# Moving 128 small on-chip copies of an S5 stage from GpSimd's DMA queue to SyncE's

## The chip, the cores and the metric

The program runs on one core of one Trainium2 chip. Its time is the device time of one execution in microseconds (us), from the runs; the profile is one of those executions, taken by the hardware profiler. Lower is better. Everything is float32.

## The reference

The model is a first block of two mixers (multi-head latent attention, then an S5 state-space mixer) and a second block (pooling and gating mixer, cross attention, convolutional feed-forward). The change touches only the S5 mixer. Its core, cut:

```python
def _s5_direction(u_ctx, u_lat, lam, dt, bmat, cmat):
    lam_bar = jnp.exp(lam * dt[:, None])
    b_bar = ((lam_bar - 1.0) / lam)[..., None] * bmat
    def step(h, u_chunk):
        bu = jnp.einsum('btgs,gps->btgp', u_chunk.astype(jnp.complex64), b_bar)
        _, xs = lax.associative_scan(_ssm_combine, (a, bu), axis=1)
        xs = xs + powers[None] * h[:, None]
        y = jnp.einsum('btgp,gsp->btgs', xs, cmat).real
        return xs[:, -1], y
...
for direction in range(2):       # forward, and the flipped sequence
    ...
    y_l, y_c = y_l + yl, y_c + yc
```

There are 128 groups of 16 channels with 64 complex states each, 256 context and 256 latent tokens, and two directions.

## The kernel before

The kernel is one program for all five engines, each with its instructions in a fixed, hand-written order, tied together by semaphores. The S5 mixer cuts time into chunks of L5 = 8 tokens. Within a chunk the output is a convolution of the inputs with a short response; between chunks a scan carries the states. The 128 groups are handled as 64 pairs, in NB5 = 16 blocks of BLK = 4 pairs. One block passes through these steps:

- `responses` (TensorE) multiplies tables of B and of C times powers of lambda into one bank: for each pair, 32 rows (2 groups of 16 channels) with the response at all 15 lags.
- `kfs` (ScalarE, line 1522) copies that bank to the tile `kf` in SBUF, in four copies, one for each pair. `kf` is a single buffer, so before it writes, `kfs(b)` waits until all copies out of it for block b-1 have landed (lines 1519 and 1520).
- `spread` (line 655) builds the block-Toeplitz matrix `t0`: for each of the 8 positions s in a chunk, the response is copied to 16 partitions at s*16, shifted by s. [...] For each s there are two such DMAs, one for the even group of the pair (rows 0 to 15 of `kf`), one for the odd group (rows 16 to 31). Each moves 16 partitions by 4 runs of 128 floats, 32 KB. The even ones are issued by SyncE (SP) in `spread`, the odd ones by GpSimd (POOL) in a loop at its end (line 2349). Both wait for `kf_set`, that is, for the four copies.
- `outputs` (TensorE, lines 1104 and 1112) waits for both halves of `t0`, multiplies the inputs with it, and adds the states' part. `tokens` (ScalarE, line 1532), `back` (TensorE, line 1123; ScalarE, line 1538) then carry the result on.
- beside it `tables`, `bmats` and `inputs` prepare the inputs of the scan, and `scan` (VectorE) runs it.

`t0` has two buffers, `kf` one. SP's queue also carries the loads from HBM of every block. Its order in the loop over b is: the table for B of block b+3 (line 641, 1 MB), `spread(b+1)`, the turns of block b+2 (line 647, 512 KB), B of block b+4 (line 650, 128 KB), and the table for C of block b+3 (line 644, 1 MB). All names in `arena` below are pieces of one tile: the profile shows a copy of `spread` as arena<-arena.

After the sixteenth block TensorE starts the next stage (line 1159) on the finished `yt`.

Of the kernel before, what the change touches and what calls it, by code (L numbers as in the profile page):

```python
# [13 lines left out]
P = 128  # L14
# [14 lines left out]
G5, CH5, ST5 = 128, 16, 64  # L29
L5 = 8  # L30
# [3 lines left out]
BLK = 4  # L34
NB5 = GP5 // BLK
# [110 lines left out]
def program(nc, a, out, spill_bc, spill_bt, spill_cp, spill_trig):  # L146
    ctx = ExitStack()
    with ctx:
# [3 lines left out]
        def sem(name):  # L152
            return ctx.enter_context(nc.semaphore(name))
# [137 lines left out]
        t0 = [c2(BLK, 2, P) for _ in range(2)]  # L291
# [6 lines left out]
        kf = c2(BLK, KW5)  # L298
# [139 lines left out]
        bmat_set = sem("bmat_set")  # L438
        kf_done = sem("kf_done")
        kf_set = sem("kf_set")  # L440
        t0_in = [sem(f"t0_even{i}_in") for i in range(2)]
        t0_odd_in = [sem(f"t0_odd{i}_in") for i in range(2)]
        ub_set = sem("ub_set")
        in_done = sem("in_done")
        decays_clear = sem("decays_clear")
# [5 lines left out]
        y_done = sem("y_done")  # L451
# [80 lines left out]
        def _(sp):  # L532
# [118 lines left out]

            def spread(b):
                for s in range(L5):
                    lo = (L5 - 1 - s) * CH5
                    sp.dma_start(t0[b % 2][s * CH5:(s + 1) * CH5, :, 0, :], kf[0:CH5, :, lo:lo + P]).then_inc(t0_in[b % 2], 16)  # L655

            sp.wait_ge(slot_done, ring_at["mla_out"] + 8)
            sp.wait_ge(h_ctx, 2 * KD)
# [20 lines left out]
            load_bt(2)  # L679
            sp.wait_ge(kf_set, BLK)  # L680
            spread(0)
            for b in range(2):
                sp.wait_ge(bbd_set, b + 1)
                load_b(b + 2)
            for b in range(NB5):
                if b + 3 < NB5:
                    sp.wait_ge(btt_done, 4 * (b + 2))
                    load_bt(b + 3)
                if b + 1 < NB5:
                    sp.wait_ge(kf_set, BLK * (b + 2))  # L690
                    if b >= 1:
                        sp.wait_ge(y_done, b)
                    spread(b + 1)
                if b + 2 < NB5:
                    sp.wait_ge(x5_set, 4 * (b + 1))
                    load_trig(b + 2)
                if b + 4 < NB5:
                    sp.wait_ge(bbd_set, b + 3)
                    load_b(b + 4)
                sp.wait_ge(y_done, b + 1)  # L700
                if b + 3 < NB5:
                    load_cp(b + 3)
                if b >= NB5 - 3 and b % 3:
                    s = 2 + (b % 3 - 1)
                    load((at + s) % NSLOT, rows8(wg, s % 2, s // 2 * E_BR))
# [38 lines left out]
        def _(pe):  # L744
# [351 lines left out]

            def outputs(b):

                pe.wait_ge(t0_in[b % 2], 128 * (b // 2 + 1))
                pe.wait_ge(t0_odd_in[b % 2], 128 * (b // 2 + 1))  # L1100
                pe.wait_ge(ytok_set, 2 * BLK * b)
                for q in range(BLK):
                    for g in range(2):
                        pe.matmul(psum[6 + g][q * NCL:(q + 1) * NCL, 0:P], ub[b % 2][:, q, g, NCL:NC5], t0[b % 2][:, q, g, :],
                                  start=True, stop=False)
                pe.wait_ge(x5_set, b * 4 + 4)
                for d in range(2):
                    for z, x in enumerate(x5[b % 2]):
                        for q in range(BLK):
                            for g in range(2):  # L1110
                                r = slice(g * ST5, (g + 1) * ST5)
                                mm = pe.matmul(psum[6 + g][q * NCL:(q + 1) * NCL, 0:P], x[r, d, q, :],
                                               cp[b % 3][r, z, d, q, :, :].rearrange("p i c -> p (i c)"),
                                               start=False, stop=(d == 1 and z == 1))
                mm.then_inc(y_done, 1)
# [19 lines left out]
            for b in range(NB5):  # L1135
                if b + 1 < NB5:
                    responses(b + 1)
                    inputs(b + 1)
                if b + 2 < NB5:
                    tables(b + 2, 0)  # L1140
                outputs(b)
                if b + 2 < NB5:
                    tables(b + 2, 1)
                back(b)
# [140 lines left out]
        def _(act):  # L1285
# [229 lines left out]
            def kfs(b):  # L1515

                act.wait_ge(kf_done, b + 1)
                if b >= 1:
                    act.wait_ge(t0_in[(b - 1) % 2], 128 * ((b - 1) // 2 + 1))
                    act.wait_ge(t0_odd_in[(b - 1) % 2], 128 * ((b - 1) // 2 + 1))  # L1520
                for q in range(BLK):
                    act.copy(kf[0:2 * CH5, q, :], psum[2][q * 2 * CH5:(q + 1) * 2 * CH5, 0:KW5]).then_inc(kf_set, 1)  # L1522

# [28 lines left out]
            for d in range(2):  # L1552
                bmats(1, d)
            b_diagonal(1)
            kfs(0)
            for b in range(NB5):
                if b + 1 < NB5:
                    kfs(b + 1)
                if b + 2 < NB5:
                    bmats(b + 2, 0)  # L1560
                    b_diagonal(b + 2)
                tokens(b)
                if b + 2 < NB5:
                    decays(b + 2)
                    u_block(b + 2)
                    bmats(b + 2, 1)
                back(b)
# [18 lines left out]
            with turns(act, 8, NSLOT) as i:  # L1586
                for s in range(2):
                    u = u0 + s
                    act.wait_ge(slot_done, i + (at + 2 * s + 2))
                    for m in range(2):  # L1590
                        act.wait_ge(x_new, i + (16 + 2 * s + m - 4 + 1))
                        g = mod[:, 1, :, :].rearrange("p m j -> p (m j)")[:, bass.ds(i * 2 + (2 * (2 * s + m) + 4 * KD + 1), 1)]
# [662 lines left out]
        def _(pool):  # L2255
# [84 lines left out]
            pool.wait_ge(p_link, count[0] + 4)  # L2340
            pool.sem_inc(decays_clear, 1)

            for b in range(NB5):
                pool.wait_ge(kf_set, BLK * (b + 1))
                if b >= 2:
                    pool.wait_ge(y_done, b - 1)
                for s in range(L5):
                    lo = (L5 - 1 - s) * CH5
                    pool.dma_start(t0[b % 2][s * CH5:(s + 1) * CH5, :, 1, :], kf[CH5:2 * CH5, :, lo:lo + P])\  # L2349
                        .then_inc(t0_odd_in[b % 2], 16)  # L2350


_INS = ["x", "c", "ctx", "c_ctx", "w_mod", "b_mod", "ln_g", "ln_b", "mla_w_in", "mla_q_norm", "mla_kv_norm", "mla_w_uq",
# [21 lines left out]
```

## Time and profile before

| | |
|---|---|
| median of 3 runs | 1927.4 us (1922.37 to 1927.44) |
| the profiled execution | 1927.44 us, span 1925.4 us |
| TensorE busy | 1726.9 us, 90% of the span |
| VectorE, ScalarE, GpSimd busy | 624.7, 451.0, 577.9 us |
| GpSimd's copies for `t0`, line 2349 | 128, 64.9 us, mean 515 ns |
| SyncE's copies for `t0`, line 655 | 128, median 598 ns |

The blocks of the S5 mixer run from about 936 to 1117 us of the span. The chain in section 4 of a profile page is followed back from the last instruction: at each step to what released it. "SPq" and "POOLq" are issue times in the queue of that engine; "DMA" is the time from the start of an issue until the data have landed. Shares of busy time are means over stages with different limits, so the stage must be read by itself.

### The profile page before, as it was taken

To read this page: it belongs to the slowest core of one execution; us is meant where nothing else is said; L and a number is where in the kernel's file an instruction comes from. 1 tells how busy PE (TensorE), PEld (TensorE's weight loads), DVE (VectorE), ACT (ScalarE), POOL (GpSimd) and SP (SyncE) were. 2 spreads that over 40 slices of the span, in tenths; PEclk is the share of its full clock that TensorE was granted. 3 is DMA by queue.
4 is the path that set the end of the run, shared out by engine and by line. 5 is a ranking of instruction groups with operands and counts; after the bars stand their busy time and mean duration, and the time that the engine had idled before them with its cause. 6 is when DMAs were issued, how large, how long until landed. Compare 5 with 4: busy or idle time off the path is not lost.

```text
span 1925.4 us, 25305 instructions
## 1 busy us (share of the span) xinstructions
PE 1726.9 (90%) x9720; PEld 1257.9 (65%) x9720; DVE 624.7 (32%) x1168; ACT 451.0 (23%) x1010; POOL 577.9 (30%) x579
## 2 busy tenths in 40 slices
PE   7779997999999987999778789999989988999997
PEld 3324443454444446888667678888878876788886
DVE  2513594456452012220466620000123122133301
ACT  1301433333330001001566620000030101144300
POOL 0018999999999921000233300000000000000000
PEclk9889999999999998999987889999999999999998
DMA  9793642222252420225699754444333332344431
GB/s 307 212 293 133 215 173 99 85 94 95 90 172 97 154 87 22 66 87 203 197 284 289 243 163 153 152 152 153 131 109 131 111 109 88 102 152 151 148 130 61
DMA packets 219288, 283.59 MB, mean 147 GB/s; under 512 B 22498, under 2 KB 201285, under 8 KB 210757
## 3 DMA queue, kind: packets, MB, share of 16 engines
q1 hardware_dynamic: 205765, 227.90, 37.0%
q0 software_dynamic: 11136, 46.15, 7.1%
q10 hardware_dynamic: 2304, 8.39, 1.1%
q8 instruction: 57, 0.93, 0.2%
q14 instruction: 26, 0.21, 0.0%
HBM read 226.82 MB, written 47.19 MB: 142 GB/s over the span
## 4 chain that ended last, share of the span: by engine, by line
PE 79%; DMA 6%; SPq 5%; ACT 5%; DVE 4%; issue 2%; POOL 0%; DVEq 0%; ACTq 0%; PEldq 0%
PE bank L842 37%; PE bank L1159 12%; PE bank L1028 6%; DMA arena<-arena 4%; SPq L655 4%; PE bank L800 3%; PE bank L904 2%; DMA ring<-in_w_mod 2%; PE bank L865 2%; PE bank L965 2%; PE bank L1215 1%; ACT arena L1522 1%; PE bank L937 1%; PE bank L936 1%; PE bank L934 1%
## 5 line engine op out<-in xcount | busy, mean ns | idle before, releaser
L842 PE MATMUL bank<-ht,ring 128*128 128x256 f32 (+1 forms) x1664 | 418.8, 415 | 9.8 <-DVE ht L2123 9.0
L842 PEld LDWEIGHTS bank<-ht,ring 128*128 128x128 f32 x1664 | 318.0, 191 | 109.7 <-issue 71.2
L1159 PE MATMUL bank<-arena,ring 128*128 128x256 f32 x1024 | 223.8, 382 | 1.0 <-PEq L1150 1.0
L1159 PEld LDWEIGHTS bank<-arena,ring 128*128 128x128 f32 x1024 | 196.2, 192 | 28.3 <-issue 1.2
L842 PE MATMUL bank<-gate,ring 128*128 128x256 f32 (+1 forms) x640 | 197.4, 472 | 4.4 <-DVE gate L2176 3.4
L842 PEld LDWEIGHTS bank<-gate,ring 128*128 128x128 f32 x640 | 123.7, 194 | 77.7 <-issue 63.7
L1028 PE MATMUL bank<-ring,ht 128*128 128x256 f32 x512 | 113.4, 383 | 12.1 <-DVE ht L1833 12.1
L1028 PEld LDWEIGHTS bank<-ring,ht 128*128 128x128 f32 x512 | 98.0, 192 | 26.0 <-issue 12.5
L842 PE MATMUL bank<-arena,ring 128*128 128x256 f32 x480 | 106.8, 385 | 3.9 <-DVE arena L2238 3.9
L800 PE MATMUL bank<-ring,cond 128*2 128x256 f32 x384 | 88.2, 393 | 22.0 <-DMA ring<-in_w_mod 22.0
L842 PEld LDWEIGHTS bank<-arena,ring 128*128 128x128 f32 x480 | 93.0, 194 | 17.5 <-DVE arena L2238 4.3
L2349 POOL DMA_DIRECT2D arena<-arena x128 | 64.9, 515 | 123.0 <-ACT arena L1522 115.1
L800 PEld LDWEIGHTS bank<-ring,cond 128*2 128x2 f32 x384 | 33.1, 87 | 76.0 <-issue 29.8
L2095 DVE SCALAR_TENSOR_TENSOR gate<-bank,col,gate 128x256 f32<-128x256 f32 x16 | 7.7, 481 | 198.9 <-ACT gate L1582 198.9
L1925 DVE TENSOR_SCALAR arena<-arena 128x256 f32<-128x256 f32 (+1 forms) x64 | 69.0, 1077 | 2.3
L1917 DVE TENSOR_REDUCE arena<-bank 128x1 f32<-128x256 f32 (+1 forms) x64 | 35.7, 558 | 93.3 <-PE bank L937 52.9
L1405 ACT ACTIVATE arena<-bank,arena 128x256 f32<-128x256 f32 (+1 forms) x64 | 37.2, 581 | 103.1 <-DVE arena L1918 103.1
L2025 DVE COPY arena<-bank 64x256 f32 x64 | 27.0, 422 | 99.8 <-PE bank L1039 98.0
L2338 POOL MEMSET ht<- 128x512 f32 x1 | 0.5, 525 | 175.5 <-PE bank L842 175.5
L1093 PE MATMUL bank<-gate,arena 128*64 128x64 f32 x1024 | 49.6, 282 | 3.7 <-ACT arena L1495 3.7
L904 PE MATMUL bank<-arena 128*128 128x512 f32 x96 | 45.4, 610 | 8.2 <-ACT arena L1385 8.2
L2231 DVE SCALAR_TENSOR_TENSOR arena<-arena,col 128x256 f32<-128x256 f32 x44 | 21.3, 485 | 94.9 <-ACTq L1673 92.9
(353 smaller groups left out, 2355.3 us busy)
## 6 DMA issues: line engine op xcount, KB each, us to landing
ring<-in_s_w_glu SPq DMA_DIRECT2D x32, 1024.0 KB, 5.5
ring<-in_w_mod SPq DMA_DIRECT2D x24, 1024.0 KB, 5.9
ring<-in_w_up SPq DMA_DIRECT2D x22, 1024.0 KB, 5.1
s_b_powers<-arena POOLq DMA_DIRECT2D x16, 1024.0 KB, 4.5
s_c_powers<-arena POOLq DMA_DIRECT2D x16, 1024.0 KB, 4.8
ring<-in_s_w_in SPq DMA_DIRECT2D x16, 1024.0 KB, 5.4
arena<-s_b_powers SPq DMA_DIRECT2D x16, 1024.0 KB, 10.7
ring<-s_c_powers SPq DMA_DIRECT2D x10, 1024.0 KB, 7.4
```

The source lines that it names most:

```text
L655: sp.dma_start(t0[b % 2][s * CH5:(s + 1) * CH5, :, 0, :], kf[0:CH5, :, lo:lo + P]).then_inc(t0_in[b % 2], 16)
L800: mm = pe.matmul(psum[6 + s % 2][0:2, 0:MT2], cond[:, k, :], ring[:, s % NSLOT, k, :], start=(k == 0), stop=(k == KD - 1))
L842: mm = pe.matmul(psum[2 * (u % 2) + m][:, 0:mv.free_size()], ring[:, sl, k, m * P:(m + 1) * P], mv, start=(kg == 0 and k == 0), stop=(kg = ...
L865: mm = pe.matmul(psum[2 * s + m][0:M, :], ring[:, sl, k, m * P:m * P + M], ht[:, k, :], start=(k == 0), stop=(k == KD - 1))
L904: mm = pe.matmul(bank[:, :], att_uq[b][:, c, lo:hi], qn[:, c, :], start=(c == 0), stop=(c == 1))
L965: mm = pe.matmul(bank[:, S:T], ckv_tok[:, k, :], pt_lat[:, :, k, :], start=(k == 0), stop=(k == 3))
L1028: mm = pe.matmul(psum[2 * (u % 2) + s4 // 2][:, s4 % 2 * S:(s4 % 2 + 1) * S], ht[:, k, s4 * P:(s4 + 1) * P], ring[:, sl, k, :], start=(k = ...
L1093: mm = pe.matmul(psum[4 + z][g * ST5:(g + 1) * ST5, (d * BLK + q) * NC5:(d * BLK + q + 1) * NC5], bmat[:, z, d, q, g * ST5:(g + 1) * ST5], ...
L1159: mm = pe.matmul(psum[4 * par + 2 * (s // 2) + m][:, 0:S], ring[:, sl, k, m * P:(m + 1) * P], yt[:, kg * 8 + k, :], start=(kg == 0 and k = ...
L1405: act.activation(prob[e][:, t, 0:w], psum[2 + t][:, 0:w], ACT.Exp, bias=sm[:, e, 1, t:t + 1], scale=SM_SCALE, accum_out=sm[:, e, 2, t:t + ...
L1925: ts(prob[e][:, t, 0:w], prob[e][:, t, 0:w], sm[:, e, 3, t:t + 1], None, ALU.mult).then_inc(prob_set, 1)
L2349: pool.dma_start(t0[b % 2][s * CH5:(s + 1) * CH5, :, 1, :], kf[CH5:2 * CH5, :, lo:lo + P])\
```

## The change

The odd half of the copies moves from GpSimd's queue to SyncE's. `spread` issues sixteen DMAs for a block where it issued eight; GpSimd's loop is gone; the two semaphores of each buffer become one with a target of 256.

```diff
-        t0_in = [sem(f"t0_even{i}_in") for i in range(2)]
-        t0_odd_in = [sem(f"t0_odd{i}_in") for i in range(2)]
+        t0_in = [sem(f"t0_in{i}") for i in range(2)]
...
             def spread(b):
                 for s in range(L5):
-                    lo = (L5 - 1 - s) * CH5
-                    sp.dma_start(t0[b % 2][s * CH5:(s + 1) * CH5, :, 0, :], kf[0:CH5, :, lo:lo + P]).then_inc(t0_in[b % 2], 16)
+                    for g in range(2):
+                        lo = (L5 - 1 - s) * CH5
+                        sp.dma_start(t0[b % 2][s * CH5:(s + 1) * CH5, :, g, :],
+                                     kf[g * CH5:(g + 1) * CH5, :, lo:lo + P]).then_inc(t0_in[b % 2], 16)
...
-                pe.wait_ge(t0_in[b % 2], 128 * (b // 2 + 1))
-                pe.wait_ge(t0_odd_in[b % 2], 128 * (b // 2 + 1))
+                pe.wait_ge(t0_in[b % 2], 256 * (b // 2 + 1))
...
-                    act.wait_ge(t0_in[(b - 1) % 2], 128 * ((b - 1) // 2 + 1))
-                    act.wait_ge(t0_odd_in[(b - 1) % 2], 128 * ((b - 1) // 2 + 1))
+                    act.wait_ge(t0_in[(b - 1) % 2], 256 * ((b - 1) // 2 + 1))
...
-            for b in range(NB5):
-                pool.wait_ge(kf_set, BLK * (b + 1))
-                if b >= 2:
-                    pool.wait_ge(y_done, b - 1)
-                for s in range(L5):
-                    lo = (L5 - 1 - s) * CH5
-                    pool.dma_start(t0[b % 2][s * CH5:(s + 1) * CH5, :, 1, :], kf[CH5:2 * CH5, :, lo:lo + P])\
-                        .then_inc(t0_odd_in[b % 2], 16)
```

What stands in SP's queue for two blocks in the middle of the loop, before (gate, xc and ring are the tiles in which turns, B and the tables of C lie):

```order
L655 DMA arena<-arena 16x4x128 x8
L647 DMA gate<-s_turns 128x1024
L650 DMA gate<-s_b_and_c 128x256
L644 DMA ring<-s_c_powers 128x2048
L641 DMA arena<-s_b_powers 128x2048
L655 DMA arena<-arena 16x4x128 x8
```

and the same place of SP's queue now:

```order
L655 DMA arena<-arena 16x4x128 x16
L646 DMA gate<-s_turns 128x1024
L649 DMA gate<-s_b_and_c 128x256
L643 DMA ring<-s_c_powers 128x2048
L640 DMA arena<-s_b_powers 128x2048
L655 DMA arena<-arena 16x4x128 x16
```

The eight odd copies stand between the eight even ones; the four loads keep their order but come after sixteen copies. GpSimd's program ended, before, with

```order
L2336 TENSOR_SCALAR xl<-xl 128x2048
L2338 MEMSET ht 128x512
L2339 MEMSET ht 128x512
L2349 DMA arena<-arena 16x4x128 x128
L148 UNCONDITIONAL_BRANCH
```

and ends now with

```order
L2335 TENSOR_SCALAR xl<-xl 128x2048
L2337 MEMSET ht 128x512
L2338 MEMSET ht 128x512
L148 UNCONDITIONAL_BRANCH
```

so that GpSimd has nothing left to do in the blocks.

## Rows read from the trace of the kernel before

**Rows 1.** The page, section 4: the chain that ended last, by line.

```profile
PE bank L842 37%; PE bank L1159 12%; PE bank L1028 6%; DMA arena<-arena 4%; SPq L655 4%; PE bank L800 3%; PE bank L904 2%; DMA ring<-in_w_mod 2%; PE bank L865 2%; PE bank L965 2%; PE bank L1215 1%; ACT arena L1522 1%; PE bank L937 1%; PE bank L936 1%; PE bank L934 1%
```

**Rows 2.** Stretch 955.50:1107.82; length, busy PE PEld DVE ACT POOL, PEclk, DMA share, GB/s.

```profile
955.50:1107.82 152.32, 120.31 (x2684) 102.36 (x2682) 104.86 (x208) 102.17 (x286) 52.66 (x104) 0.84 0.88 274
```

**Rows 3.** The chain of the same stretch by line, in shares of it.

```profile
by line: DMA arena<-arena 42.5%; SPq L655 38.1%; ACT arena L1522 11.0%; issue 5.7%; POOL arena L2349 2.2%; ACT arena L1538 0.3%; ACTq L1520 0.2%; ACT arena L1495 0.1%
```

**Rows 4.** The chain in order of time, one block; start us, us, what.

```profile
1015.40 0.36 ACT arena L1522
1015.78 0.59 SPq L655
1016.42 0.60 SPq L655
...
1019.62 0.60 SPq L655
1020.27 3.93 DMA arena<-arena
1024.26 0.35 ACT arena L1522
```

**Rows 5.** The same chain: landings of blocks 0, 6, 11, 14 and 15.

```profile
942.16 2.00 DMA arena<-arena
...
1007.42 6.79 DMA arena<-arena
...
1067.76 2.86 DMA arena<-arena
...
1103.81 2.03 DMA arena<-arena
...
1112.34 4.61 DMA arena<-arena
```

**Rows 6.** Timeline of SP's queue; start us, us, engine line op.

```profile
945.74 5.94 SPq L655 DMA_DIRECT2D arena<-arena  x8
...
955.50 6.47 SPq L655 DMA_DIRECT2D arena<-arena  x8
...
1000.57 0.43 SPq L641 DMA_DIRECT2D arena<-s_b_powers  x1
...
1020.91 0.58 SPq L647 DMA_DIRECT2D gate<-s_turns  x1
...
1023.73 0.43 SPq L641 DMA_DIRECT2D arena<-s_b_powers  x1
...
1056.56 0.43 SPq L641 DMA_DIRECT2D arena<-s_b_powers  x1
...
1093.46 0.45 SPq L644 DMA_DIRECT2D xc<-s_c_powers  x1
...
1107.82 5.12 SPq L655 DMA_DIRECT2D arena<-arena  x8
```

**Rows 7.** All issues of line 655: duration ns min/median/max, first and last start.

```profile
L655 SPq DMA_DIRECT2D arena<-arena x128: 591/598/2034, 936.5 to 1112.3; - x128
```

**Rows 8.** Timeline of POOL, one block (idle time before it in brackets).

```profile
1016.05 4.05 POOL L2349 DMA_DIRECT2D arena<-arena  x8 [9.27 <-ACT arena L1522]
```

**Rows 9.** Timeline of ACT: the copies to `kf` of blocks 1 and 2.

```profile
944.24 1.48 ACT L1522 COPY arena<-bank 32x240 f32<-32x240 f32 x4 [7.79 <-DMA arena<-arena]
...
954.01 1.46 ACT L1522 COPY arena<-bank 32x240 f32<-32x240 f32 x4
```

**Rows 10.** Timeline of PE: `outputs` of block 14, then of block 15.

```profile
1110.13 1.16 PE L1112 MATMUL bank<-ring,arena 64*32 64x128 f32 x64
...
1117.00 1.11 PE L1104 MATMUL bank<-arena,gate 128*32 128x128 f32 x16 [2.69 <-DMA arena<-arena]
...
1118.03 1.96 PE L1112 MATMUL bank<-xc,arena 64*32 64x128 f32 x64
```

## The prediction

> **What bounds the kernel now.** I read the chain by line first, to see whether the copies into `t0` are on it at all. They are: "SPq L655" has 4% of the whole span, and "DMA arena<-arena", their landing, another 4% [rows 1], although TensorE is busy 90% of the time. So there is one stage that TensorE does not bound. The stretch from the start of `spread(2)` at 955.50 to the start of `spread(15)` at 1107.82 [rows 6] holds 13 blocks in 152.32 us [rows 2]: 11.72 us for each. TensorE is busy for 120.3 us of it, VectorE for 104.9, ScalarE for 102.2, or 7.9 us of a block, GpSimd for 52.7 [rows 2]; none is full.
>
> The chain of that stretch says what is: landings 42.5%, SP's issues 38.1%, the copies to `kf` 11.0%, gaps 5.7%, GpSimd's issues 2.2% in one block [rows 3]. In order of time it is one closed loop [rows 4]: the last copy to `kf` at 1015.40, eight issues on SP from 1015.78 with 0.64 us from start to start (1015.78 to 1019.62 in six steps), the last one's landing, 3.93 us from its start, and at 1024.26 the next copy to `kf`. `kf` is a single buffer, so nothing overlaps: a block is copies, issues, landing, one behind the other. For a mean block the landing is 0.425 x 152.32 / 13 = 4.98 us, and all else 11.72 - 4.98 = 6.74 us. GpSimd issues its eight beside SP: from 1016.05 for 4.05 us [rows 8], so until 1020.10, while SP's end at 1020.27 + 0.59 = 1020.86. That half of the issue costs the loop nothing today.
>
> **The change part by part.** It removes 128 issues from GpSimd, 64.9 us of its work, all of it beside SP's: gain 0. It adds 128 issues to SP, 8 in each block. An issue of this shape takes at least 591 ns and in the median 598 [rows 7], with the gap 0.64 us. They stand between `kf_set` and the last landing, on the loop: 8 x 0.64 = 5.12 us a block. The wait with one semaphore instead of two costs and gains nothing that I can size above 0.05 us.
>
> What can give back is the landing. It was 2.00 to 6.79 us [rows 5], and the difference is data queued ahead: before each `spread` SP issues 2.6 MB of tables in four loads, and the DMA engines are busy 88% of the time [rows 2]. The time from the last table's issue to the start of the last copy's issue orders it. Block 6: 1000.57 to 1007.42, 6.85 us, landing 6.79. Block 14, with one table fewer: 1093.46 to 1103.81, 10.35 us, landing 2.03. Block 11: 1056.56 to 1067.76, 11.20 us, landing 2.86 [rows 5, 6]. In the new loop the next `spread` starts 2.2 (landing) + 1.5 (copies [rows 9]) = 3.7 us after the start of the last issue, and the last table is issued 3.5 us after it (1020.27 to 1023.73 [rows 4, 6]) or a little sooner. The last of sixteen copies is then issued 15 x 0.64 = 9.6 us on, with the stalls that SP has in many blocks (6.47 us for eight issues instead of 5.12 [rows 6]) some 10.2, so 10 to 11.5 us behind the last table, where landings were 2.0 to 2.9. There is also less left over from the block before, since a longer block has the same bytes to move: 0.88 x 11.72 = 10.3 us of DMA work in about 14. I take 2.2 us, near the two rows at the floor (2.00 and 2.03), and keep 2.0 and 2.9 as this case's ends; the far end, nothing given back, is 4.98.
>
> New block: 6.74 + 5.12 + 2.2 = 14.06 us. Thirteen of them: 182.8 us, 30.5 more than 152.3.
>
> The ends of the stage:
> - Block 0: its landing was 2.00 already [rows 5], so nothing comes back: +5.1.
> - Block 1: before, the copies to `kf` began at 944.24 and, for block 2, at 954.01 [rows 9], 9.77 us, with ScalarE's own work filling most of it. Now: 1.50 of copies, 5.35 to the last of eight issues (5.94 - 0.59 [rows 6]), 5.12, 2.0 of landing and 0.05 are 14.0: +4.3.
> - Block 15: before, TensorE's L1104 began 9.18 us after SP's issues (1107.82 [rows 6] to 1117.00) and L1112 began at 1118.03, ending 1119.99, 12.2 us after them; it needs the scan too [rows 10]. Now the landing comes at 9.6 + 2.0 = 11.6 us and L1104 and L1112, 0.6 and 1.2 to 2.0 us, behind it: 13.4 to 14.2 us, so +1.2 to +2.0. I take +2.0.
>
> Sum: 30.5 + 5.1 + 4.3 + 2.0 = +41.9 us. The profiled execution took 1927.44 us, the median of the runs 1927.4, so the sum needs no shift: 1969.3 us.
>
> Moved past by the added copies are the four table loads of SP's queue. Turns, first in line, were issued 5.1 us after the start of a `spread` (1020.91 [rows 6]) and now come at 10.2. The scan that needs them is that of block b+2, and its result is wanted two copies of the loop later; with scans of some 8 us (104.9 / 13 of VectorE busy [rows 2]) there are over 9 us of slack, and a longer block gives more. The tables of B and C are loaded for b+3. So I cost this at 0; were the slack gone, the price would be at most the 5.1 us of delay once, since each block would be late by the same. TensorE's idle time grows, and its granted clock of 0.84 in the stretch [rows 2] may sink; it is not on the loop, and at the end its L1112 of block 15 already took 1.96 us against 1.16 for block 14 [rows 10]. Cost 0, at most 1 us.
>
> The Trainium skill (DMA: Bandwidth & Descriptors, Issuing engines are not separate DMA queues) says that issuing from several engines only saves the sequencer's time to start a DMA, usually small beside the DMA itself. For these 32 KB copies the trace disagrees on "small": 0.60 us of issue against a landing of 2.03 us that includes it [rows 5, 7], eight times over.
>
> **The rivals.**
> 1. The landing gives nothing back, because it is not backlog but the cost of sixteen small copies at once, or because the loads push back. For it: only a few landings were near 2 us. Against it: blocks 0 and 14 had the same sixteen copies and landed in 2.0. Price: 6.74 + 5.12 + 4.98 = 16.84 us a block, 13 x 5.12 = +66.6, block 0 +5.1, block 1 +7, block 15 +4: +83, 2010 us. Half of that loss would be 1990.
> 2. The engines' work, not the issue, paces the blocks, and SP's longer list counts only as throughput: 16 x 0.64 for copies and 2.1 for the four loads, 12.4 us a block, 13 x 0.7 + 2 = +11, 1938 us. It is what the Trainium skill's section above would make of the change. For it: the 88% of the DMA engines. Against it: the loop of [rows 4] has no second `kf`, and SP must wait for landing and copies in each block.
> 3. Not slower: SP's 0.59 us holds a share that GpSimd's simultaneous issues cause, and alone it issues faster. The loads of SP, of many more bytes, take only 0.43 us [rows 6]. With 0.47 from start to start and no stalls, a block is 6.74 - 7 x 0.64 - 0.5 + 15 x 0.47 + 2.2 = 11.0 us, 13 x -0.7 and some +2 at the ends: -7, 1920 us. It decides at 0.48 us, stalls kept: below that a block is no longer than 11.72. Against it: SP's last issues come when GpSimd is through (1020.10) and take the same 0.59, and the minimum of 128 is 591 ns [rows 7]. The Trainium skill (DMA: Bandwidth & Descriptors, Issuing engine by pattern) calls the hardware path of SP generally faster than GpSimd's; here an eight on SP takes 5.12 us and on GpSimd 4.05 [rows 6, 8].
>
> **How the numbers follow.** Forecast 0.78; rival 1, whole or in part, 0.13; rival 2 0.06; rival 3 0.03. The forecast's own range: without stalls and with a landing of 2.0 a block is 13.4 us, and the sum is 13 x 1.65 + 10 = +31, 1958; with a landing of 2.9 and stalls doubled it is 15.3 and +59, 1986. The range reaches a little way to rivals 1 and 2: 1953 to 1991. Changes of under 0.3%, 6 us, can't be told from none here: slower by more than that 0.97, within it 0.02, faster 0.01.
>
> **What would show it.** After the change SP's line 655 has 256 issues of a median near 600 ns; the chain by line gives SPq L655 some 8%, with DMA arena<-arena down from 4% to near 2%; starts of `spread` lie 14.1 us apart; landings lie between 2.0 and 3; the DMA share falls from 0.88 to about 0.74; POOL is idle in the stage. Everything ahead of 936 us and behind line 1159's start keeps its length. Wrong would be: landings still at 5 us (rival 1), steps of 12.4 us (rival 2), or issues near 0.43 us (rival 3); or a wait for turns or tables on the chain, which I put at nothing.

## The result: 1985.6 us, 3.1% slower

The changed kernel takes 1985.56 us (median of 4 runs, 1979.93 to 1990.72) against 1926.6 us for the kernel before; the ratio is 1.031 with a 95% interval of 1.0277 to 1.0342. The profiled execution took 1985.62 us with a span of 1983.6 us, 58.2 us more than before.

First the page of the changed kernel, section 4, the chain by line:

```profile
PE bank L843 36%; PE bank L1159 11%; SPq L655 9%; PE bank L1029 6%; PE bank L801 3%; PE bank L905 2%; DMA arena<-arena 2%; DMA ring<-in_w_mod 2%; PE bank L866 2%; PE bank L966 1%; PE bank L1215 1%; PE bank L938 1%; PE bank L937 1%; PE bank L935 1%; PE bank L936 1%
```

SP's issues of line 655 have grown from 4% to 9% of the span, and their landings have shrunk from 4% to 2% [rows 1]. The next view is the stage itself, cut at the same places as [rows 2]: the start of block 0's copies, of block 2's, of block 15's, and SP's first issue behind the stage. Columns are length, busy PE PEld DVE ACT POOL, granted clock, DMA share, GB/s.

```profile
935.06:963.57 28.51, 16.56 (x400) 14.04 (x400) 10.79 (x25) 10.76 (x28) 0.00 (x0) 0.82 0.40 104
963.57:1160.95 197.38, 127.45 (x2712) 107.87 (x2696) 104.90 (x208) 102.10 (x286) 0.00 (x0) 0.81 0.68 212
1160.95:1179.67 18.72, 4.58 (x113) 3.30 (x96) 8.07 (x16) 4.87 (x18) 0.00 (x0) 0.72 0.50 142
```

Thirteen blocks take 197.38 us, 15.18 each, against 152.32 and 11.72 [rows 2]. That is +45.1 us. GpSimd is idle, the DMA engines fell from 0.88 to 0.68 busy, and the work of VectorE and ScalarE is the same to 0.1 us. TensorE was busy 127.5 us instead of 120.3, at a granted clock of 0.81 instead of 0.84; it is not in the chain that follows. The chain of the stretch by line, answering [rows 3]:

```profile
by line: SPq L655 70.6%; DMA arena<-arena 14.7%; issue 7.4%; ACT arena L1521 7.2%; ACTq L1519 0.1%
```

The landing is now 0.147 x 197.38 / 13 = 2.23 us a block, where it was 4.98. SP's issues up to the last one are 10.72 us. In order of time, one block, answering [rows 4] (start us, us, what):

```profile
1055.31 0.36 ACT arena L1521
1055.67 0.02 issue
1055.69 0.59 SPq L655
1056.28 0.04 issue
1056.32 1.57 SPq L655
...
1063.81 0.87 SPq L655
...
1066.63 2.03 DMA arena<-arena
...
1068.74 0.35 ACT arena L1521
```

The loop is the one seen before: copies to `kf`, issues, one landing, copies. Most issues take 0.59 or 0.60 us, but the second took 1.57 and the twelfth 0.87. These longer ones are what I call stalls. SP's timeline gives each block's sum, and the source view the single issue:

```profile
935.06 10.66 SPq L655 DMA_DIRECT2D arena<-arena  x16
963.57 12.24 SPq L655 DMA_DIRECT2D arena<-arena  x16
1055.69 11.54 SPq L655 DMA_DIRECT2D arena<-arena  x16
1160.95 10.67 SPq L655 DMA_DIRECT2D arena<-arena  x16
L655 SPq DMA_DIRECT2D arena<-arena x256: 586/596/1879, 935.1 to 1171.0; - x128
```

Sixteen issues without a stall would take 15 x 0.64 + 0.60 = 10.2 us. The mean of blocks 2 to 14 is 11.99, so 1.79 us of stalls in a block. For the kernel before the same count is 5.70 us against 5.08: 0.62 us.

### The profile page after: what moved, and what is told of

Same layout as the page of the kernel before. It is cut to its first block, busy times and chain, and to the rows that moved or that the text cites. A ratio compares the mean times of both kernels' runs of the same rounds, so it can differ in the third digit from the quotient of the medians.

```text
span 1983.6 us, 25291 instructions
## 1 busy us (share of the span) xinstructions
PE 1735.4 (87%) x9720; PEld 1263.8 (64%) x9720; DVE 624.5 (31%) x1168; ACT 450.7 (23%) x1010; POOL 512.5 (26%) x451
## 4 chain that ended last, share of the span: by engine, by line
PE 76%; SPq 10%; DVE 4%; ACT 4%; DMA 4%; issue 2%; DVEq 0%; ACTq 0%; PEldq 0%
PE bank L843 36%; PE bank L1159 11%; SPq L655 9%; PE bank L1029 6%; PE bank L801 3%; PE bank L905 2%; DMA arena<-arena 2%; DMA ring<-in_w_mod 2%; PE bank L866 2%; PE bank L966 1%; PE bank L1215 1%; PE bank L938 1%; PE bank L937 1%; PE bank L935 1%; PE bank L936 1%
## 5 line engine op out<-in xcount | busy, mean ns | idle before, releaser
L843 PE MATMUL bank<-ht,ring 128*128 128x256 f32 (+1 forms) x1664 | 423.1, 418 | 9.8 <-DVE ht L2122 9.0
L2044 DVE TENSOR_TENSOR ht<-bank,gate 128x512 f32<-128x512 f32 x16 | 11.1, 691 | 172.2 <-DMA gate<-s_turns 110.7
L2183 DVE TENSOR_TENSOR xl<-bank,xl 128x256 f32<-128x256 f32 x24 | 9.1, 420 | 131.5 <-PE bank L843 131.5
```

Of the source, the lines that this page charges most:

```text
L843: mm = pe.matmul(psum[2 * (u % 2) + m][:, 0:mv.free_size()], ring[:, sl, k, m * P:(m + 1) * P], mv, start=(kg == 0 and k == 0), stop=(kg = ...
```

## The experiments

The stage's numbers are from blocks 2 to 14 of each kernel. "Block" is the distance between starts of `spread`; some windows begin at the copies to `kf` just before it, which gives the same length. "Stalls" are what a block's issues take beyond 0.64 us from start to start and 0.60 us for the last one, in the mean. Ratios are to the kernel before; where a time comes from a single run, the text says so.

### Half of the odd copies moved

```diff
 for s in range(L5):
     for g in range(2):
+        if g == 1 and s in (1, 3, 5, 7):
+            continue                      # these four stay on GpSimd
         sp.dma_start(t0[b % 2][s * CH5:(s + 1) * CH5, :, g, :], ...)
```

> Only the odd copies of s = 0, 2, 4, 6 move to SP: twelve issues on SP and four on GpSimd for a block. Theory A (the block is one closed loop of copies to kf, SP's issues and the landing, and each issue on SP costs its full start-to-start time): a block of 12.8 to 13.5 us between the 11.7 of before and the 15.2 of the changed kernel, landing down to about 3 us, 1945 to 1956 us in all. Rival B (the copies cost nothing until SP's queue is longer than the landing's backlog; the DMA engines pace the block up to there): a block of 11.7 to 12.1 us, landing falls by all that the issues take, 1927 to 1934 us.

It took 1953.69 us, ratio 1.0135 (1.0113 to 1.0156). A block is 13.40 us. Its chain and its window:

```profile
by line: SPq L658 57.0%; DMA arena<-arena 25.7%; ACT arena L1526 8.9%; issue 7.8%; ACT arena L1499 0.3%; ACTq L1524 0.2%; ACT arena L1542 0.2%; ACTq L1510 0.0%
957.88:1132.08 174.20, 122.60 (x2700) 103.63 (x2698) 104.88 (x208) 102.29 (x286) 26.38 (x52) 0.82 0.79 240
```

The landing is 0.257 x 174.20 / 13 = 3.44 us. Twelve issues on SP cost 1.68 us of a block's length over eight, sixteen cost 3.46. So there is no free amount of issues up to which the DMA engines pace the block: rival B falls, and theory A stands with both its numbers. Stalls are 1.18 us (8.82 us for twelve issues against 7.64), between 0.62 and 1.79.

### Small tables, in the changed kernel and in the one before

```diff
-sp.dma_start(bt[b % 2]..., spill_bt[b])
+sp.dma_start(bt[b % 2]...[:, 0:n], spill_bt[b][:, 0:n])   # n = 128 from block 3 on; C and turns alike
```

> The changed kernel with the table loads of B, C and turns cut from block 3 on to 128 of 2048 (turns 1024) columns, so that the data queued ahead are nearly gone, while the number of issues on SP stays; the loads' data are left out of the computation. A block took 15.18 us, 1.79 of it stalls of SP within the first fifteen copies (issues longer than 0.6 us), where I had counted 0.6. Theory S1 (stalls come with the number of issues on SP): 1.8 us of stalls a block stay, a block of 15.0 us, 1983 us. Theory S2 (an issue stalls when the rings are full of the table loads' data): stalls near 0, a block of 13.2 to 13.4 us, 1957 to 1962 us. Landing 2.0 us in both.

It took 1968.74 us (one run); a block is 14.30 us, in the chain and the window below.

```profile
by line: SPq L661 68.8%; DMA arena<-arena 15.6%; issue 7.9%; ACT arena L1527 7.7%; ACTq L1525 0.1%
959.94:1145.85 185.91, 126.15 (x2699) 106.04 (x2700) 104.90 (x208) 102.14 (x287) 0.00 (x0) 0.82 0.29 63
```

The DMA engines are down to 0.29, and the landing is 2.23 us, as with full tables. So the changed kernel's landing had nothing left of the tables' backlog in it. The sixteen issues take 11.20 us, 1.00 us of it stalls. Neither theory had it: of 1.79 us some 0.8 goes with the tables' data, and 1.0 stays with sixteen issues and nearly idle DMA engines.

> The same cut of the table loads in the kernel before; the loads' data are left out of the computation. If the landing of 4.98 us is backlog of the tables: landing 2 to 3.5 us, a block of 8.6 to 9.3 us with ScalarE's own chain of some 8.5 us as the floor, about 1885 to 1895 us, and the distance to the changed kernel with the same cut is 4 to 6 us a block instead of 3.46. If the landing belongs to the sixteen copies themselves: landing stays at 4.5 to 5, a block of 11.2 to 11.7, 1920 to 1927 us.

It took 1905.56 us (one run), 21 us less than before. Its chain and window:

```profile
by line: SPq L661 21.1%; PE bank L1099 17.8%; ACT arena L1538 10.9%; DMA arena<-arena 10.5%; ACT arena L1501 9.4%; ACT arena L1528 5.8%; issue 5.3%; PE bank L1118 5.1%; PE bank L1065 5.1%; ACT ht L1496 3.2%; PE bank L1110 2.7%; ACT arena L1
951.13:1083.25 132.12, 110.07 (x2684) 94.34 (x2682) 103.99 (x204) 100.47 (x287) 52.45 (x104) 0.90 0.40 90
```

The landing has 10.5% of the chain where it had 42.5%; of the six landings still in it five took 1.85 to 2.19 us and one 3.76. So nearly all of the 4.98 us above the floor of 2.0 was the tables' data. The copies of the kernel before are no longer the only loop: TensorE and ScalarE appear beside SP, at 10.16 us a block and not the 8.6 to 9.3, and 1905.56 us and not the 1885 to 1895, that I expected. What was expected of the distance came true: 14.30 - 10.16 = 4.1 us between the two kernels instead of 3.5. With the backlog gone, more of the added issue time shows. Eight issues had 0.64 us of stalls here and 0.62 with full tables.

### All sixteen copies on GpSimd

```diff
-def spread(b): ...            # eight even copies on SP
+for s in range(L5):
+    for g in range(2):
+        pool.dma_start(t0[b % 2][s * CH5:(s + 1) * CH5, :, g, :], kf[g * CH5:(g + 1) * CH5, :, lo:lo + P])
```

> All sixteen copies of a block on GpSimd, none on SP. Theory A (any single queue puts its sixteen issues in the loop, at its own price, 0.51 us from start to start on GpSimd): 0.3 + 15 x 0.51 + 1.6 + a landing of 3.5 us (GpSimd's median before) is 13.0 us a block, 1944 to 1950 us: slower than before, faster than all on SP. If GpSimd's landings take 5 us as the mean did before, 14.5 us and 1966. Rival (SP is the costlier place only because its table loads stand in the same queue, and GpSimd's would be free): 11.7 us or less, 1927.

It took 1994.66 us, ratio 1.0363 (1.0339 to 1.0388): slower than all on SP, against my expectation. Its chain, then all issues of its line:

```profile
by line: POOL arena L2346 46.5%; DMA arena<-arena 39.0%; issue 7.3%; ACT arena L1518 7.0%; ACTq L1516 0.1%
L2346 POOL DMA_DIRECT2D arena<-arena x256: 514/514/582, 934.0 to 1180.1; - x128
DMA to landing us min/median/max: 1.8/5.8/8.2
```

and from the chain in order of time the landings of blocks 0, 7 and 15:

```profile
941.66 2.13 DMA arena<-arena
...
1052.84 6.68 DMA arena<-arena
...
1180.06 1.84 DMA arena<-arena
```

A block is 15.96 us. The issues were sized right, 0.465 x 207.49 / 13 = 7.42 us, without stalls (582 ns is the longest). The landing was not: in the mean 6.22 us from the start of the last issue, where SP's sixteen take 2.23. I had carried the landing of eight copies over to sixteen. From the first issue to the last landing that is about 14 us for sixteen copies.

That does not make GpSimd's copies slow in themselves: in blocks 0 and 15, beside which SP issues at most one load of 1 MB, they landed in 2.13 and 1.84 us. In the blocks between, SP has no copies to issue and sends its loads while GpSimd is still issuing: in block 7 the last table goes out at 1047.85, 5.0 us before the last copy's issue, and in the changed kernel's block 8 at 1054.32, 12.3 us before it (1066.63). It is the order by time since the last table that the prediction read from the kernel before, where 6.85 us went with a landing of 6.79. That this alone makes the 6.22 is argued from these rows; no run held the loads back.

The same trace says something on stalls. SP's loads of turns and of C, all issues, in the kernel before and then here, where SP has no copies:

```profile
L647 SPq DMA_DIRECT2D gate<-s_turns x16: 424/582/1716, 897.1 to 1104.5; - x16
L644 SPq DMA_DIRECT2D ring<-s_c_powers x10: 339/432/2010, 923.5 to 1081.1; - x10
L647 SPq DMA_DIRECT2D gate<-s_turns x16: 319/319/658, 894.4 to 1156.7; - x16
L644 SPq DMA_DIRECT2D ring<-s_c_powers x10: 339/434/446, 920.7 to 1130.2; - x10
```

With the small copies in SP's queue the issues of its loads stall too and take up to 2.0 us; without them the longest of these takes 0.66 us, although the tables are whole.

### Two buffers for `kf`

```diff
-kf = c2(BLK, KW5)
+kf2 = [c2(BLK, KW5), c2(BLK, KW5)]
...
-if b >= 1: act.wait_ge(t0_in[(b - 1) % 2], ...)     # landing of block b-1
+if b >= 2: act.wait_ge(t0_in[b % 2], ...)           # landing of block b-2
```

> The kernel before with two buffers for kf: the copies to kf of block b wait for the landing of block b-2. Theory A (the single kf closes the loop of copies, issues and landing): opened, a block is paced by the DMA engines (10.3 us of work) or TensorE and ScalarE chains of the same length: 10.3 to 11.2 us instead of 11.7, 1905 to 1920 us. Rival (SP's wait for y_done, which needs the landing of the block before, closes the same loop anyway): 11.5 to 11.8 us, 1924 to 1928 us.

> The changed kernel with two buffers for kf. Theory A: landing (2.2 us) and copies (1.6 us) leave the loop and SP's own queue is what is left, 12.0 us for sixteen copies with their stalls and 2.1 us for the four loads: 14.1 us a block instead of 15.2, 1969 to 1973 us, so still slower than before by about 2.3%, because of SP's issue time alone. Rival (the added time is the closed loop, not SP's throughput): at most 12 us a block, 1930 to 1945 us.

On the kernel before it took 1923.34 us, ratio 0.9976 (0.9958 to 0.9994), with a block of 11.69 us. On the changed kernel 1972.91 us, ratio 1.0234 (1.0206 to 1.0261), with a block of 14.55 us. The chain of the first over blocks 2 to 14, and its window:

```profile
by line: PE bank L1096 17.8%; ACT arena L1535 15.0%; issue 13.2%; PE bank L1115 9.5%; DMA arena<-arena 9.1%; PE bank L1062 6.8%; SPq L658 6.5%; ACT arena L1498 5.4%; PE bank L1074 4.7%; PE bank L1107 4.6%; ACT ht L1493 2.8%; PE bank L1126 2
951.50:1103.41 151.91, 116.11 (x2687) 96.68 (x2688) 104.28 (x208) 101.39 (x286) 52.44 (x104) 0.89 0.94 280
```

The closed loop is gone from the chain: issues and landings have 15.6% of it together, where they had 82.8% with GpSimd's [rows 3]. But the block is as long as before. What takes its place in the chain, TensorE's and ScalarE's own work with the gaps called "issue" at 13.2%, is just as long, and the DMA engines are 0.94 busy. So theory A's mechanism showed and its gain did not; the block length is the rival's, for another reason than its own.

In the changed kernel with two `kf`, SP is what is left (part of SP's queue, one block's end and the next one's start):

```profile
1034.45 0.58 SPq L648
1035.03 0.04 issue
1035.07 0.45 SPq L651
1035.52 0.04 issue
1035.56 0.43 SPq L645
1035.99 0.04 issue
1036.04 0.43 SPq L642
1036.47 0.05 issue
1036.57 0.59 SPq L658
```

and the only wait of SP in the thirteen blocks (us in total, times, longest):

```profile
SPq L651 <- ACTq L1516: 0.4, 1, 0.4
```

SP goes from the last table to the next copies with no wait: sixteen copies of 12.43 us with 2.2 us of stalls, and four loads of some 2.1 us, are the 14.55. Theory A held, with its total of 1969 to 1973; its block of 14.1 was short by the stalls again. The chain of these blocks has SP's issues at 70% and, at 12.8%, three landings of a table of C, whose loads stand in the same queue. So the queue's own issue time is over 11.7 us even where nothing waits for a landing.

### Two buffers and small tables

Both edits, in the kernel before.

> Two buffers for kf in the kernel before, and the table loads cut as in the runs with small tables (their data are left out of the computation). With two kf alone a block stayed at 11.69 us, with small tables alone it was 10.16. Theory D (with the loop open, the DMA engines, 0.94 busy, pace the block): without the tables' data the block falls below 10.16 us, to the length of ScalarE's and TensorE's own chain, 8.5 to 9.5 us, 1880 to 1895 us. Rival Y (SP's wait for y_done closes the loop again whatever kf does): 10.0 to 10.3 us, 1903 to 1907 us, no better than small tables alone.

It took 1897.35 us (one run) with a block of 9.98 us:

```profile
by line: PE bank L1102 26.6%; ACT arena L1541 20.6%; PE bank L1121 10.4%; PE bank L1068 9.4%; ACT arena L1504 8.9%; issue 5.7%; PE bank L1113 5.5%; ACT ht L1499 4.7%; PE bank L1080 3.9%; PE bank L1132 1.6%; ACT gate L1508 1.4%; PE bank L108
950.05:1079.00 128.95, 107.73 (x2659) 91.75 (x2660) 103.96 (x207) 100.00 (x284) 52.44 (x104) 0.91 0.40 90
```

It lies between the two theories' totals, and the block just under the rival's 10.0. No issue and no landing is among the chain's large shares, so SP's wait for y_done does not close the loop, and TensorE and ScalarE alone take 10.0 us, longer than my 8.5 to 9.5. With full tables the same kernel has a block of 11.69. The 1.7 us between come from the tables' data, the only difference of the two runs, and part of it is in the "issue" gaps: 0.132 x 11.69 = 1.5 us against 0.057 x 9.98 = 0.6.

### What a copy's issue costs, and whose queue the tables are in

```diff
-sp.dma_start(t0[...][s * CH5:(s + 1) * CH5, :, g, :], kf[..., :, lo:lo + P])
+sp.dma_start(t0[...][s * CH5:(s + 1) * CH5, 0:1, g, :], kf[..., 0:1, lo:lo + P])     # from block 2 on
```

> The changed kernel with each copy from block 2 on cut to one of its four runs (16 partitions x 128 floats, a quarter of the bytes and descriptors), the number of issues kept; three quarters of t0's data are left out of the computation. Theory I (the 0.60 us is the price of an issue as such): 0.59 to 0.60 us stays, a block of 14.6 to 15.2 us, 1976 to 1986 us. Rival D (it is the price of a copy's 64 runs being described): issues of 0.42 to 0.48 us, a block of 12.5 to 13.2 us, 1950 to 1960 us; the loads of tables with their 128 runs take 0.43.

It took 1977.19 us (one run); a block is 14.57 us, with 1.34 us of stalls and a landing of 2.1 us. All its issues:

```profile
L656 SPq DMA_DIRECT2D arena<-arena x256: 507/589/1988, 937.6 to 1165.9; - x128
```

589 ns in the median for a quarter of the data, 596 for all of it: theory I. Smaller copies do not make the issue shorter; the block's 0.6 us less is mostly stalls, 1.34 us instead of 1.79.

```diff
-sp: load_bt(b + 3); ... load_cp(b + 3)
+pool: load_bt(b + 3); ... load_cp(b + 3)       # copies, turns and B stay on SP
```

> The changed kernel with the loads of the tables of B and C issued by GpSimd, on its own queue; the sixteen copies, turns and B stay on SP. A block of the changed kernel had 1.79 us of stalls in SP's first fifteen issues; with small tables 0.92 was left. Theory R (the part that goes with the tables is SP's own queue being full of their data): stalls fall to about 0.9 us, a block of 14.2 to 14.4 us, 1967 to 1973 us. Theory C (it is contention for the DMA engines, from whatever queue): stalls stay at 1.5 to 2.0, a block of 15.0 to 15.4 us, 1980 to 1988 us. The rest, about 0.9 us in sixteen issues, stays in both.

It took 1987.63 us, ratio 1.0306 (1.0275 to 1.0336), no better than the changed kernel. Its chain and window:

```profile
by line: SPq L655 62.6%; DMA arena<-arena 22.2%; issue 6.6%; ACT arena L1507 4.9%; PE bank L1098 2.2%; PE bank L1090 1.3%; SPq L681 0.1%; ACTq L1505 0.1%
962.09:1164.46 202.37, 133.67 (x2699) 111.92 (x2700) 104.90 (x208) 102.09 (x286) 12.37 (x23) 0.79 0.66 196
```

The sixteen issues take 11.30 us, stalls of 1.10: near the 0.9 of theory R. But the landing is 0.222 x 202.37 / 13 = 3.46 us instead of 2.23, and the block, 15.57 us, is longer than R's and C's. The tables' data now hold up SP's issues less and its copies' landings more. The Trainium skill (DMA: Bandwidth & Descriptors, Issuing engines are not separate DMA queues) says that transfers issued from different engines run on the same 16 DMA engines and interleave there; the trace agrees, with the 0.7 us won in stalls and 1.2 us lost in landing.

The move changed more than the queue, and the two can't be told apart here. SP has two loads fewer in each block, and the tables go out later:

```profile
1031.54 0.54 POOL L2322 DMA_DIRECT2D arena<-s_b_powers  x1 [0.93 <-PE bank L1046]
1038.35 4.23 DMA arena<-arena
```

Here the last table's issue stands 6.8 us before the last copy's, and 12.3 in the changed kernel. The longer landing fits that time as well as it fits the other queue.

## Why the prediction came out so

The forecast was 1969.3 us, +41.9; the measured time is 1985.6, inside the stated range of 1953 to 1991, and the profiled span grew by 58.2 us. The direction, the loop and the place were right. One term of the sum was too small, and the range held the result in part by luck, as said below.

- **The loop.** Shown: in the changed kernel issues, landing, gaps and copies to `kf` are 99.9% of the chain, and with two `kf` the landing and the copies leave it.
- **GpSimd's share is free, so removing it gains nothing.** Shown: POOL is idle in the stage, and the loop has no gain to set against SP's issues: copies to `kf` and gaps take 0.146 x 15.18 = 2.2 us a block, and took 0.167 x 11.72 = 2.0.
- **Landing, 2.2 us.** Measured 2.23. It gave back 2.75 us of 4.98. Half moved it is 3.44, so it falls with the issues ahead of it, and small tables take nothing further off it. Rival 1 (nothing given back) fell. Its half price, 1990 us, comes close to the measured time, but by a landing of some 3.6 us, which is not what was measured.
- **Eight more issues, 5.12 us: the step that failed.** The spacing of 0.64 us was right (median 596 ns). But I let the stalls stand at the amount that eight issues have, 0.6 us in a block; they grow with the number of issues, and faster than it: 0.62 us for eight, 1.18 for twelve, 1.79 for sixteen. Sixteen issues took 11.99 us where eight took 5.70: 6.29 us more, not 5.12. The 1.17 us more than forecast, thirteen times, are 15.2 us, and the miss of the thirteen blocks is 45.1 - 30.5 = 14.6. I had put "stalls doubled" in the upper end only. That end's 15.3 us a block is near the measured 15.18 by luck: it adds up a landing of 2.9 us and 1.2 us of stalls, and measured were 2.23 and 1.79.
- **The ends of the stage.** From start to start block 0 grew by 13.65 - 9.27 = 4.4 us (forecast 5.1), block 1 by 14.86 - 9.76 = 5.1 (4.3). From block 15's copies to SP's first issue behind the stage it was 18.72 us against 16.12, +2.6 (2.0). The sum of the stage is 57.1 us. Outside it the span is 1.4 us shorter ahead and 2.5 us longer behind, which I had at 0.
- **What was moved past.** The turns came later, and VectorE waited for them 103.4 us in thirteen blocks, the largest wait of the stage; in the kernel before it was 27.5 us. It is not in the chain, as forecast: the slack held.

```profile
DVE ht L2044 <- DMA gate<-s_turns: 103.4, 13, 17.4
```

- **Rival 2** (12.4 us a block, throughput alone). SP alone, with nothing to wait for, needs 14.55, so its price was wrong by the same stalls; and the loop does not leave it the choice. **Rival 3** (faster issues without GpSimd beside them) fell with a minimum of 586 ns against 591.

What a stall is stays open. Stalls come at changing places in a block and make single issues up to 1.4 us longer (2034 ns at most before, 1879 now). Of sixteen issues' 1.79 us, 1.00 stays when the tables are small. GpSimd's issues have none, and SP's loads have next to none where all copies are on GpSimd. So in this stage's runs they come with small copies in SP's own queue, and among sixteen the tables' data add to them. No run here names their source.

No version here that does the whole work beats both kernels by much: two `kf` in the kernel before is at 0.9976, clear of 1 but by 0.2%.

## What to carry to other kernels

A DMA issue has a price of its own on SP, here 0.60 us whether it moves 8 or 32 KB. So a long list of small copies that a later step waits for as a whole is a candidate for two queues that issue at the same time: of the four splits run here, eight and eight gave the shortest block (11.72 us, against 13.40, 15.18 and 15.96). Look at what the landing wait is made of before counting the added issues in full: here it gave back 2.75 us of a block. Take the mean of a group's whole time and not the median of one issue, and count the long issues with the number of issues: scaled from 0.62 us for eight they would have been 1.24 us for sixteen, which is half of what was missing; the other half no row of the kernel before showed.

## What the runs showed of the hardware

- Sixteen copies of 32 KB issued by GpSimd at 0.51 us each land 6.22 us after the last issue's start while SP sends its tables beside them, and 1.84 and 2.13 us after it in the two blocks with at most one such load beside them. Issued by SP at 0.64 us each, behind its tables, they land 2.23 us after it. When the tables are sent seems to count for more than which engine issues the copies.
- SP's loads took up to 2010 ns to issue where the small copies were in its queue, and at most 658 ns where they were not.
- The issue of a copy costs 589 ns at a quarter of its data and 596 ns in full.
- With eight issues in a block the stalls did not depend on the tables' data (0.62 and 0.64 us); with sixteen they did (1.79 and 1.00).
